# Second mixer of a two-block network: context normalised beside the q blocks, squares by the bank, one front step for a pair of instructions, kv loaded ahead

## The chip, the cores and the metric

The kernel is one program on 1 core of one Trainium2 chip. Times are device microseconds of that core, and the metric is the median over repeated executions of the program. The profile is one execution recorded by the hardware profiler; its times count from its first instruction. PE is TensorE, PEld its weight loads, DVE VectorE, ACT ScalarE, POOL GpSimd and SP SyncE.

## The reference

Two residual blocks work on 1024 tokens of width 1024. The first (dilated attention, a conformer convolution and a gated MLP) is not touched. The second has 256 context tokens and a modulation row, and mixes tokens by a gated delta rule beside a pooling branch. What bears on the change, cut:

```python
h = rms_norm_2(x, g_pre_mix_2) * (1 + scale) + shift        # and the same for ctx_2
q, k, v, z, gates, pool = split(h @ w_in_2)                 # q of the tokens; k, v of tokens and context
q, k, v = silu(depthwise_conv(., width 5))                  # along the tokens, each 128 columns by themselves
q, k = l2_normalize(split_heads(.))                         # 4 heads of 128; q scaled by 128 ** -0.5
# gated delta rule, chunks of 64, both directions, context first:
S_t = exp(g_t) S_{t-1} (I - beta_t k_t k_t^T) + beta_t k_t v_t^T;   o_t = S_t^T q_t
x = x + gate * rms_norm_2(concat(rms(o) * silu(z), pooled) @ w_out_2, g_post_mix_2)
```

In chunked form each tile of 128 tokens needs the inverse of a unit lower triangular matrix for each head and direction. The kernel gets it from 16-wide diagonal blocks, solved by forward substitution, and two doubling levels.

## The kernel before

A planner writes all work down as steps (`add`), and a program for each engine then issues its part of every step in that order, with waits on semaphores. Independent work stands in `streams`: lists of generators. `pump` takes the next step of one stream in turn, `finish_background` pumps until all are empty, `next_slot` pumps until a ring's buffer is free. The order of the steps is the order on every engine's queue, so a waiting instruction holds up all that stands behind it on that engine.

*second_projections.* The norm stream (`norm_steps`) normalises the two context tiles and then token tiles 4 to 7 while TensorE projects z for the first half's tokens; then twelve column blocks of 128 follow (j = 0 to 3 q, 4 to 7 k, 8 to 11 v), each with up to three parts: first half's tokens, second half's tokens and, from j = 4, the context. fp32 products are made of three products of rounded high and low halves (names in `_hi`, `_lo`, `whi`, `wlo`). ScalarE brings a part from its PSUM bank to the `pad` row, VectorE makes the five taps (L2533, L2539), ScalarE the silu (L2193), TensorE turns the tiles into a bank of four (L1855). For q and k the columns are normalised there: `qkv_square` (L2204: four squares with an accumulator), `qkv_root` (L2212, L2524), `qkv_scale` (L2208: four copies with a factor) and a store. ScalarE also splits each weight block (L2061), VectorE makes its low part (L2297). `pump(3)` after each part moves the steps of earlier blocks on. `pooling` makes boxes beside them from j = 3.

*delta_rule.* Five batches q hold two tiles in each direction d. `front` makes, for each job (a batch's tile and direction), the decayed triangle A (L2612), the products of the keys, `lower` (L2620), then `pack`: a mask on GpSimd (L1815), a reduce on VectorE (L2626) and a store of the diagonal blocks. `substitute` loads four packs at once (M), makes their sign (L2640, L2641), solves rows 1 to 15 in groups (L2650, L2653, two instructions for each row), copies XT (L2658), stores, and loads the blocks for each tile (`inner_load`, Tc and Wc). `prepare` makes a tile: `expand` on GpSimd (L1823 W and T, L1825 kbe, L1826 kv), two levels (L1830 C, L2668), `prep_wu`, `prep_decay` (L2266 E), `prep_mask`, `prep_attn` (L2684 attnT). `recur` carries the state. All are streams with one step for each turn, so the two directions' tiles run in rounds, eight for a tile of tokens and seven for one of context. Each direction has one kv buffer, read last by kdec (L1835) in `prep_wu`; the load of kv stands in `expand`.

*second_mix_outputs.* `modulated_row` loads a row of weights, spreads a modulation row over the partitions (L2507) and multiplies the two (L2511); it is made twice, for `mix_post` and `post`. The stream `rows(0)` then brings pooled columns (L2282 mix_hi on ScalarE, L2708 mix_lo on VectorE) and normed outputs (L2713 to L2727, L2423) of the first four tiles to the form that the output projection reads.

Of the kernel before, what the change touches and what calls it, by code (L numbers as in the profile page):

```python
# [152 lines left out]
class Plan:  # L153
# [879 lines left out]
    def modulated_row(self, row, spread, gain, index, free):  # L1033
        self.add("row_load", src=broadcast(gain, D), dst=row[:, :], free=latest(free), sem=f"in_row{index}")
        landed = self.count(f"in_row{index}", 16)
        st = self.add("row_spread", "row", dve=1, dst=spread[:, :, :], free=latest(free), ready=self.mod_ready,
                      src=self.mod[:, index * KD:(index + 1) * KD, 0].unsqueeze(2).to_broadcast([P, KD, P]))
        spread_done = st.dve_done
        for h in range(2):
            b, bank_free = self.take()  # L1040
            cols = slice(h * HALF, (h + 1) * HALF)
            st = self.add("row_gain", "row", dve=1, bank=self.bank[b], bank_free=bank_free, full=self.full(b),
                          spread=[spread[:, 4 * h + k, :] for k in range(4)], spread_done=spread_done, landed=landed,
                          row=row[:, cols])
            self.release(b, st.dve_done)
        return [st.dve_done]

    def second_projections(self, free, x2):
# [7 lines left out]
        def project_z(half):  # L1056
# [11 lines left out]
            for q in blocks:  # L1068
# [3 lines left out]
        late = []  # L1072
        self.streams = [[
            self.norm_steps(lambda t: (P, a["ctx_2"][0, t * P:(t + 1) * P, :], t * P, ()), range(CT), c[0], c[1],
                            self.mix_gain[:, 1, :], self.mod[:, 0:KD, 1], self.work, free, self.mix_gain_ready, late),
# [3 lines left out]
        project_z(0)  # L1079
        self.finish_background()  # L1080
        ready = latest(ready, late)
# [11 lines left out]
        work, boxes = [], []  # L1093
        self.streams = [work, boxes]
        pool_step = self.pooling(x, ready, free)

        def convolve(j, i, pad, acc, put):
# [13 lines left out]
            for t0 in range(0, len(tiles), 4) if j < 8 else ():  # L1111
                part = tiles[t0:t0 + 4]
                b, bank_free = self.take()
                held.append(b)
                one = self.add("qkv_square", "qkv", act=len(part), bank=self.bank[b], bank_free=bank_free, full=self.full(b),
                               pieces=[acc[:, t:t + P] for t in part], silu=silu, free=row_free, width=width,
                               squares=[(row[:, t0 + k, :], self.bank[b][:, k * P:(k + 1) * P], norms[r][:, t0 + k:t0 + k + 1])
                                        for k in range(len(part))])
                yield
            if held:  # L1120
                st = self.add("qkv_root", "qkv", act=1, dve=1, root=norms[r][:, 0:len(tiles)], squared=one.act_done,
                              bias=tiny[:, 1:2] if j < 4 else tiny[:, 0:1], tiny_ready=tiny_ready)
                root_done = st.dve_done
                yield
            for n, b in enumerate(held):
                t0 = 4 * n
                st = self.add("qkv_scale", "qkv", act=len(tiles[t0:t0 + 4]), root_done=root_done,
                              scaled=[(row[:, t0 + k, :], self.bank[b][:, k * P:(k + 1) * P], norms[r][:, t0 + k:t0 + k + 1])
                                      for k in range(len(tiles[t0:t0 + 4]))])
                self.release(b, st.act_done)  # L1130
                yield
# [11 lines left out]
            self.add("qkv_store", src=row[:, 0:n, :], ready=st.act_done, out=f"out_rows{r}",  # L1143
# [3 lines left out]
        for j in range(12):  # L1147
            i, (pad, acc), pad_free = self.next_slot(ring)
            block = self.weights_take("qkv")
            parts = [(x[0], slice(0, HALF), 2), (x[1], slice(0, HALF), 2 + HALF)] + \  # L1150
                ([(c, slice(0, CTX), C0)] if j >= 4 else [])
            for src, sl, at in parts:
                n = sl.stop - sl.start
                b, st = self.project("qkv", "qkv", n, self.column_terms(block, src, KD, sl), [block.ready, ready], act=1,
                                     dst=pad[:, at:at + n], free=pad_free)
                self.release(b, st.act_done)
# [10 lines left out]
        flipped = pad[0:4 * DH, 0:S + CTX]  # L1167
        for src, sl, at in ((x[0], slice(0, HALF), 0), (x[1], slice(0, HALF), HALF), (c, slice(0, CTX), S)):
# [112 lines left out]
    def delta_rule(self, free):  # L1281
# [93 lines left out]
        def front():  # L1375
# [17 lines left out]

            for n, (q, slot, d, t) in enumerate(jobs):
# [4 lines left out]
                if n + 1 < len(jobs) and len(begun) == n + 1 and not lower.busy():  # L1399
                    begin()  # L1400
# [4 lines left out]
                one = self.add("lower", "front", dve=4, L=L, decayed=decayed, ready=latest(self.gates_ready),  # L1405
                               bank=self.bank[b2], bank_free=f2, full=self.full(b2), turned=turned_ready[t],
                               kT=[kT[:, t, h * P:(h + 1) * P] for h in range(DH)],
                               beta=[self.beta[:, t, DH * d + h:DH * d + h + 1] for h in range(DH)])
# [4 lines left out]
                st = self.add("pack", "front", pool=1, dve=1, L=L, lower=one.dve_done, masked=masked, masked_free=latest(masked_free),  # L1413
                              own=own[:, :].unsqueeze(1).unsqueeze(3).to_broadcast([P, DH, NB, BLK]), consts=consts, pack=pack[:, :, :],
                              pack_free=latest(pack_free), out=f"out_pack{j}",
                              target=s["blocks"][q, 0, slot].rearrange("h b (r c) -> (b r) h c", c=BLK))
                masked_free = [st.dve_done]
                token = self.count(f"out_pack{j}", 16)
                packed.free[j] = [token]
                written[q].append(token)  # L1420
# [37 lines left out]
        def prepare(d, t):  # L1458
            while t not in inners[d]:
                yield  # L1460
# [6 lines left out]
            i, kvt, kv_free = kv[d].next()  # L1467
            landed = self.count(f"in_kv{d}", 16)
# [3 lines left out]
            one = self.add("expand", g, pool=4, sem=g, m=m, free=latest(mfree), src=s["qkv"][t, :, DW:3 * DW], kv=kvt[:, :],  # L1472
                           kv_sem=f"in_kv{d}", kv_free=latest(kv_free, self.qkv_stored), landed=landed, k3=k3, v3=v3, c_landed=c_landed,
# [117 lines left out]
    def second_mix_outputs(self, free, o_sb, x2):  # L1591
# [8 lines left out]
        gain_ready = self.modulated_row(gain, spread, a["g_post_mix_2"], 2, free)  # L1600
        self.post_ready = self.modulated_row(self.post, spread, a["g_post_ffn_2"], 5,
                                             latest(free, gain_ready, self.total(*[f"bank{b}" for b in range(8)])))
# [38 lines left out]
        self.streams = [[rows(0, ready[0])]]  # L1641
# [18 lines left out]
def sync_program(sp, plan, sems):  # L1660
    w = Once(sp, sems)
    for st in plan.steps:
# [67 lines left out]
        elif kind == "expand":  # L1730
# [107 lines left out]
def tensor_program(pe, plan, sems):  # L1838
# [19 lines left out]
    for st in plan.steps:  # L1858
# [124 lines left out]
        elif kind == "lower":  # L1983
# [66 lines left out]
def scalar_program(act, plan, sems):  # L2050
    w = Once(act, sems)
    for st in plan.steps:
# [146 lines left out]
        elif kind == "qkv_square":  # L2199
# [3 lines left out]
            for dst, y, total in st.squares:  # L2203
                act.activation(dst, y, ACT.Square, scale=st.width ** 0.5, accum_out=total).then_inc(sems["qkv_act"], 1)  # L2204
        elif kind == "qkv_scale":
            w.wait_ge(*st.root_done)
            for dst, y, root in st.scaled:
                act.activation(dst, y, ACT.Copy, scale=root).then_inc(sems["qkv_act"], 1)  # L2208
        elif kind == "qkv_root":
            w.wait_ge(*st.squared)  # L2210
# [77 lines left out]
def vector_program(dve, plan, sems):  # L2288
    w = Once(dve, sems)
    for st in plan.steps:  # L2290
# [660 lines left out]
```

## Time and profile before

| | us |
|---|---|
| median of 3 runs | 4305.19 |
| lowest and highest | 4304.44, 4306.77 |
| the profiled execution | 4311.44 |
| its span, first to last instruction | 4309.6 |
| PE busy in the span | 3712.2 |
| VectorE busy | 1972.2 |
| ScalarE busy | 1251.3 |
| GpSimd busy | 298.4 |

Busy time counts an engine's instructions without their waits; the mean granted clock of TensorE was 0.919 of full speed. The part that the diff touches lies between 2331 and 3500 us: second_projections to 2742, delta_rule to 3279, second_mix_outputs behind it.

### The profile page before, as it was taken

What the parts mean: (1) busy time and instruction counts of PE and PEld (TensorE: products, weight loads), DVE (VectorE), ACT (ScalarE), POOL (GpSimd) and SP (SyncE); (2) the same over time, 40 slices, a digit from 0 to 9 for tenths busy, and PEclk for the clock granted to TensorE, in tenths of its full rate; (3) what the DMA queues carried; (4) which work ended last, traced back from release to release, by engine and by line L of the source; (5) the groups of instructions that cost most, each with busy time, mean ns of one, the idle gap of its engine ahead of it and who ended that gap; (6) DMA issues with size and microseconds to landing.
All of it is one profiled execution on the core that took longest, in us unless ns stands there. A gap on an engine that the chain in (4) does not pass through costs nothing.

```text
span 4309.6 us, 44218 instructions
## 1 busy us (share of the span) xinstructions
PE 3712.2 (86%) x17841; PEld 3044.9 (71%) x17841; DVE 1972.2 (46%) x3406; ACT 1251.3 (29%) x2062; POOL 298.4 (7%) x374
## 2 busy tenths in 40 slices
PE   7799999898578999999998678576785689999998
PEld 5577877777365788888876566465775568877876
DVE  5654243444564533333343545444555544444542
ACT  3133232233323322322232443221121222223321
POOL 1000000000000000000000000034331000000000
PEclk9889898899789999999999899788897899999999
DMA  3512111111243533333333211211112332233322
GB/s 110 88 52 64 43 56 57 48 51 57 79 162 121 187 133 127 142 113 132 117 118 114 70 66 56 71 57 40 28 37 75 111 98 79 82 116 125 98 91 76
DMA packets 147920, 382.05 MB, mean 89 GB/s; under 512 B 46734, under 2 KB 49539, under 8 KB 147716
## 3 DMA queue, kind: packets, MB, share of 16 engines
q1 hardware_dynamic: 125204, 305.07, 21.7%
q0 software_dynamic: 22512, 74.14, 5.9%
q8 instruction: 142, 2.33, 0.2%
q14 instruction: 62, 0.51, 0.0%
HBM read 325.07 MB, written 54.07 MB: 88 GB/s over the span
## 4 chain that ended last, share of the span: by engine, by line
PE 51%; DVE 10%; DMA 4%; ACT 4%; issue 3%; POOL 2%; POOLq 0%; SPq 0%; DVEq 0%; ACTq 0%
PE bank L1844 32%; PE bank L1925 12%; PE bank L1849 4%; DMA scratch_x<-x 1%; DVE acc L2539 1%; PE bank L1855 1%; DVE wlo L2297 1%; ACT whi L2061 1%; DMA x<-scratch_x 1%; DMA conv<-scratch_conv 1%; DVE prod L2650 0%; DVE X L2653 0%; PE bank L1913 0%; PE bank L1941 0%; PE bank L1940 0%
## 5 line engine op out<-in xcount | busy, mean ns | idle before, releaser
L2297 DVE TENSOR_TENSOR wlo<-raw,whi 128x1024 fp32r<-128x1024 f32 (+1 forms) x421 | 504.2, 1202 | 979.5 <-ACT whi L2061 977.6
L1844 PE MATMUL bank<-half_hi,whi 128*128 128x512 f32 x1672 | 667.8, 399 | 16.8 <-DVE h_lo L2327 8.9
L1844 PE MATMUL bank<-half_hi,wlo 128*128 128x512 f32 x1672 | 664.0, 397 | 0.0
L1844 PE MATMUL bank<-half_lo,whi 128*128 128x512 f32 x1672 | 663.0, 397 | 0.0
L2061 ACT ACTIVATE whi<-raw 128x1024 fp32r<-128x1024 f32 (+1 forms) x421 | 433.9, 1036 | 572.0 <-PE bank L1925 273.1
L1844 PE MATMUL bank<-h_hi,whi 128*128 128x512 f32 x1032 | 420.7, 408 | 3.0 <-DVE h_lo L2423 1.6
L1844 PE MATMUL bank<-h_hi,wlo 128*128 128x512 f32 x1032 | 412.7, 400 | 0.0
L1844 PE MATMUL bank<-h_lo,whi 128*128 128x512 f32 x1032 | 411.7, 399 | 0.0
L1844 PEld LDWEIGHTS bank<-half_hi,whi 128*128 128x128 f32 x1672 | 316.3, 189 | 91.3 <-issue 19.3
L1844 PEld LDWEIGHTS bank<-half_lo,whi 128*128 128x128 f32 x1672 | 316.6, 189 | 74.8 <-issue 0.5
L1844 PEld LDWEIGHTS bank<-half_hi,wlo 128*128 128x128 f32 x1672 | 315.6, 189 | 72.7
L2364 DVE SCALAR_TENSOR_TENSOR conv<-u,vec,conv 128x1024 f32<-128x1024 f32 x240 | 307.9, 1283 | 6.3
L1925 PE MATMUL bank<-whi,a_hi 128*128 128x512 f32 x640 | 257.4, 402 | 12.5 <-issue 12.5
L1925 PE MATMUL bank<-whi,a_lo 128*128 128x512 f32 x640 | 254.7, 398 | 0.0
L1925 PE MATMUL bank<-wlo,a_hi 128*128 128x512 f32 x640 | 254.7, 398 | 0.0
L1844 PEld LDWEIGHTS bank<-h_hi,whi 128*128 128x128 f32 x1032 | 199.0, 193 | 49.2 <-issue 3.7
L1844 PEld LDWEIGHTS bank<-h_hi,wlo 128*128 128x128 f32 x1032 | 198.0, 192 | 45.8
L1844 PEld LDWEIGHTS bank<-h_lo,whi 128*128 128x128 f32 x1032 | 198.7, 193 | 43.4 <-issue 0.5
L1844 PE MATMUL bank<-v,turned 128*128 128x65 f32 x560 | 102.5, 335 | 65.6 <-ACT turned L2118 65.1
L1925 PEld LDWEIGHTS bank<-whi,a_hi 128*128 128x128 f32 x640 | 121.3, 190 | 41.4 <-issue 13.4
L1844 PEld LDWEIGHTS bank<-v,turned 128*128 128x128 f32 x560 | 94.9, 250 | 78.5 <-ACT turned L2118 77.8
L1925 PEld LDWEIGHTS bank<-wlo,a_hi 128*128 128x128 f32 x640 | 121.4, 190 | 29.5
(378 smaller groups left out, 5436.3 us busy)
## 6 DMA issues: line engine op xcount, KB each, us to landing
raw<-in_t_ffn_in_dram SPq DMA_DIRECT2D x88, 512.0 KB, 4.5
raw<-in_t_up_dram SPq DMA_DIRECT2D x88, 512.0 KB, 3.5
raw<-in_t_mod_dram SPq DMA_DIRECT2D x48, 512.0 KB, 3.6
raw<-in_t_ffn_out_dram SPq DMA_DIRECT2D x44, 512.0 KB, 3.6
raw<-in_t_down_dram SPq DMA_DIRECT2D x44, 512.0 KB, 3.5
raw<-in_t_glu_dram SPq DMA_DIRECT2D x32, 512.0 KB, 3.5
raw<-in_t_qk_dram SPq DMA_DIRECT2D x24, 512.0 KB, 3.5
scratch_x<-x POOLq DMA_DIRECT2D x24, 512.0 KB, 4.8
```

Source lines behind the costliest of these rows:

```text
L1844: done = pe.matmul(out, lhsT, rhs, start=n == 0, stop=n == len(terms) - 1)
L1849: done = pe.matmul(bank[:, h * P:(h + 1) * P], lhsT, rhs, start=True, stop=True)
L1855: done = pe.transpose(bank[:width, n * P:n * P + rows], piece, ident[:rows, :rows])
L1925: done = pe.matmul(st.banks[t][:, :], a, b, start=st.first and n == 0, stop=st.last and n == len(terms) - 1)
L2061: act.activation(st.hi, st.raw, ACT.Copy).then_inc(sems["weight_act"], 1)
L2297: dve.tensor_tensor(st.lo, st.raw, st.hi.bitcast(F32), ALU.subtract).then_inc(sems["weight_dve"], 1)
L2364: dve.scalar_tensor_tensor(st.acc, src, weight, st.acc, ALU.mult, ALU.add).then_inc(done, 1)
L2539: dve.scalar_tensor_tensor(st.acc, src, weight, st.acc, ALU.mult, ALU.add).then_inc(done, 1)
```

## The change

- The context's norm steps are a stream of their own beside the q blocks. The first half's tokens of j = 0 and j = 1 are projected before the norm stream has ended, each with `pump(2)`; the context's parts (from j = 4) and the gates wait for `late_ctx`. The pads are cleared before z is projected. `pooling` starts at j = 3, once the context's stream is empty.
- `qkv_square` is one ACT square over the bank and one DVE reduce; `qkv_scale` is one DVE product of the bank with the broadcast roots.
- `front` makes one step of a job: the key products (`lower_square`), the next job's `begin`, `lower`, and the pack of the job before (that of a batch's fourth job at once). Four steps of it stand before the loop, not eight.
- `substitute` waits two steps behind its load, not four, and solves in three groups, not four.
- `kv_load` is a step of its own at the start of `prepare`, ahead of the wait for the inner blocks.
- The two `modulated_row` calls are a stream beside `rows(0)`.

```diff
-    def modulated_row(self, row, spread, gain, index, free):
+    def modulated_row(self, row, spread, gain, index, free, done):
...
+        yield
         for h in range(2):
...
             self.release(b, st.dve_done)
-        return [st.dve_done]
+            yield
+        done.append(st.dve_done)
...
-        project_z(0)
-        self.finish_background()
-        ready = latest(ready, late)
...
+        project_z(0)
+        for j in range(2):
+            begin(j)
+            part(j, x[0], slice(0, HALF), 2, first)
+            self.pump(2)
+        self.finish_background()
+        ready = latest(ready, late)
+        self.streams = [work, boxes, context]
...
-                one = self.add("qkv_square", "qkv", act=len(part), bank=self.bank[b], bank_free=bank_free, full=self.full(b),
+                one = self.add("qkv_square", "qkv", act=1, dve=1, bank=self.bank[b], bank_free=bank_free, full=self.full(b),
...
+                st = self.add("qkv_scale", "qkv", dve=1, root_done=root_done, dst=row[:, 4 * k:4 * k + n, :],
+                              y=self.bank[b][:, 0:n * P].rearrange("p (t c) -> p t c", c=P),
+                              root=norms[r][:, 4 * k:4 * k + n].unsqueeze(2).to_broadcast([P, n, P]))
...
         for j in range(12):
...
+            if j not in begun:
+                begin(j)
+            if j == POOL_AFTER[0]:
+                while context:
+                    self.pump()
+                pool_step = self.pooling(x, ready, free)
+            i, (pad, acc), pad_free, block = begun[j]
+            if j > 1:
+                st = part(j, x[0], slice(0, HALF), 2, ready)
+                self.pump(3)
+            st = part(j, x[1], slice(0, HALF), 2 + HALF, ready)
+            self.pump(3)
+            if j >= 4:
+                st = part(j, c, slice(0, CTX), C0, late_ctx)
                 self.pump(3)
...
+                st = self.add("lower_square", bank=self.bank[b2], bank_free=f2, full=self.full(b2), turned=turned_ready[t],
+                              kT=[kT[:, t, h * P:(h + 1) * P] for h in range(DH)])
+                if n + 1 < len(jobs) and len(begun) == n + 1 and not lower.busy():
+                    begin()
                 one = self.add("lower", "front", dve=4, L=L, decayed=decayed, ready=latest(self.gates_ready),
...
-                yield
-                j, pack, pack_free = packed.next()
...
+                if made:
+                    pack(*made)
+                made = (q, slot, L, one.dve_done)
+                if slot == 3:
+                    pack(*made)
+                    made = None
                 yield
...
-                for _ in range(4 if q else 1):
+                for _ in range(2 if q else 1):
                     yield
...
-                for rows in ((1, 2, 3, 4, 5, 6), (7, 8, 9, 10), (11, 12, 13), (14, 15)):
+                for rows in ((1, 2, 3, 4, 5, 6, 7, 8), (9, 10, 11, 12), (13, 14, 15)):
...
         def prepare(d, t):
+            i, kvt, kv_free = kv[d].next()
+            self.add("kv_load", src=s["qkv"][t, :, DW:3 * DW], kv=kvt[:, :], kv_sem=f"in_kv{d}",
+                     kv_free=latest(kv_free, self.qkv_stored))
+            landed = self.count(f"in_kv{d}", 16)
             while t not in inners[d]:
                 yield
...
-        for work, n in ((turning, 2), (making, 2 * 4), (solving, 1), (turning, 2), (solving, 1)):
+        for work, n in ((turning, 2), (making, 4), (solving, 1), (turning, 2), (solving, 1)):
...
-        self.streams = [[rows(0, ready[0])]]
+        self.streams = [[rows(0, ready[0])], [modulated_rows()]]
...
-            for dst, y, total in st.squares:
-                act.activation(dst, y, ACT.Square, scale=st.width ** 0.5, accum_out=total).then_inc(sems["qkv_act"], 1)
-        elif kind == "qkv_scale":
-            w.wait_ge(*st.root_done)
-            for dst, y, root in st.scaled:
-                act.activation(dst, y, ACT.Copy, scale=root).then_inc(sems["qkv_act"], 1)
+            act.activation(st.square.rearrange("p t c -> p (t c)"), st.y, ACT.Square, scale=st.width ** 0.5).then_inc(sems["qkv_act"], 1)
...
+        elif kind == "qkv_square":
+            w.wait_ge("qkv_act", st.act + 1)
+            dve.tensor_reduce(st.total, st.square, AX.X, ALU.add).then_inc(sems["qkv_dve"], 1)
+        elif kind == "qkv_scale":
+            w.wait_ge(*st.root_done)
+            dve.tensor_tensor(st.dst, st.y, st.root, ALU.mult).then_inc(sems["qkv_dve"], 1)
```

## Rows read from the trace of the kernel before

**Rows 1.** Windows: stretch, length, busy us of each engine (instructions), clock, DMA share, GB/s
```profile
2440.00:2640.00 200.00, 165.63 (x771) 135.80 (x770) 98.83 (x85) 94.79 (x273) 9.49 (x11) 0.93 0.20 65
...
2742.00:2800.00 58.00, 23.45 (x104) 21.61 (x104) 23.47 (x69) 8.16 (x13) 4.23 (x4) 0.62 0.16 47
...
2926.00:3270.00 344.00, 277.20 (x2068) 249.51 (x2069) 184.17 (x419) 67.51 (x113) 122.64 (x113) 0.90 0.11 29
```

**Rows 2.** Timeline of PE, 2390 to 2436: start, length, line, operation, idle before and releaser
```profile
2408.62 0.76 PE L1844 MATMUL bank<-half_hi,whi 128*128 128x512 f32 x1 [8.91 <-DVE h_lo L2327]
...
2413.02 0.63 PE L1844 MATMUL bank<-half_lo,whi 128*128 128x512 f32 x1
2413.45 0.63 PE L1844 MATMUL bank<-half_hi,wlo 128*128 128x512 f32 x1
```

**Rows 3.** Windows of that start
```profile
2408.60:2413.80 5.20, 5.18 (x12) 4.12 (x13) 0.00 (x0) 0.00 (x0) 0.00 (x0) 0.50 0.01 2
```

**Rows 4.** Timeline of DVE, 2380 to 2436
```profile
2390.49 0.69 DVE L2322 TENSOR_TENSOR bank<-bank,mix_gain 128x512 f32<-128x512 f32 x1
...
2393.19 0.69 DVE L2322 TENSOR_TENSOR bank<-bank,mix_gain 128x512 f32<-128x512 f32 x1
...
2397.60 0.69 DVE L2322 TENSOR_TENSOR bank<-bank,mix_gain 128x512 f32<-128x512 f32 x1
...
2425.96 5.25 DVE L2539 SCALAR_TENSOR_TENSOR acc<-pad,vec,acc 128x1024 f32<-128x1024 f32 x4
```

**Rows 5.** Timeline of DVE, 2750 to 2790
```profile
2756.36 1.13 DVE L2620 SCALAR_TENSOR_TENSOR L<-bank,beta,L 128x128 f32<-128x128 f32 x4 [4.37 <-PE bank L1849]
...
2759.58 0.68 DVE L2612 TENSOR_TENSOR A<-tri,decay 128x512 f32<-128x512 f32 x1
2764.14 1.13 DVE L2620 SCALAR_TENSOR_TENSOR L<-bank,beta,L 128x128 f32<-128x128 f32 x4 [3.88 <-PE bank L1849]
```

**Rows 6.** Timeline of POOL, 2895 to 2935
```profile
2911.77 1.05 POOL L1823 TENSOR_TENSOR W<-Wc,own 128x512 f32<-128x512 f32 x1 [13.68 <-DMA Wc<-scratch_blocks]
...
2917.91 1.04 POOL L1825 TENSOR_TENSOR kbe<-kv,bcol 128x512 f32<-128x512 f32 x1 [4.08 <-DMA kv<-scratch_qkv]
```

**Rows 7.** Timeline of ACT, 2870 to 2912
```profile
2887.05 0.60 ACT L2266 ACTIVATE E<-bank 128x512 f32<-128x512 f32 x1 [3.60 <-PE bank L1844]
```

**Rows 8.** Waits, 2742 to 3270: us in total, times, longest
```profile
POOL kbe L1825 <- DMA kv<-scratch_qkv: 19.8, 5, 6.3
```

**Rows 9.** Timeline of DVE, 3275 to 3330
```profile
3285.88 1.29 DVE L2511 TENSOR_TENSOR mix_post<-bank,mix_post 128x512 f32<-128x512 f32 x2 [5.96 <-DMA mix_post<-in_g_post_mix_dram]
...
3291.23 1.29 DVE L2511 TENSOR_TENSOR post<-bank,post 128x512 f32<-128x512 f32 x2 [3.34 <-DMA post<-in_g_post_ffn_dram]
3292.44 0.68 DVE L2708 TENSOR_TENSOR mix_lo<-prow,mix_hi 128x512 fp32r<-128x512 f32 x1
...
3299.25 0.69 DVE L2423 TENSOR_TENSOR mix_lo<-bank,mix_hi 128x512 fp32r<-128x512 f32 x1 [1.83 <-ACT mix_hi L2127]
```

**Rows 10.** Timeline of ACT, 3278 to 3300
```profile
3282.38 0.63 ACT L2282 ACTIVATE mix_hi<-prow 128x512 fp32r<-128x512 f32 x1 [20.87 <-DMA prow<-scratch_pooled]
```

**Rows 11.** Groups of instructions, 2450 to 2640: busy us, mean ns, idle before
```profile
L2208 ACT ACTIVATE rows<-bank,qnorm 128x128 f32<-128x128 f32 x64 | 17.7, 388 | 1.4 <-DVE qnorm L2524 1.4
...
L2204 ACT ACTIVATE rows<-bank 128x128 f32<-128x128 f32 x56 | 14.6, 298 | 3.2 <-PE bank L1855 3.2
L2204 ACT ACTIVATION_READ_ACCUMULATOR rows<-bank 128x1 f32 x56 | 12.8, 230 | 0.0
```

**Rows 12.** Timeline of DVE, 2840 to 2912
```profile
2881.55 1.16 DVE L2641 TENSOR_SCALAR N<-M 64x256 f32<-64x256 f32 x1
...
2885.02 0.21 DVE L2653 TENSOR_REDUCE X<-prod 128x6 f32<-128x36 f32 x1
...
2906.68 0.37 DVE L2658 COPY XT<-X 128x256 f32<-128x256 f32 x1
```

**Rows 13.** Groups of DVE instructions, 2742 to 3270, shapes apart
```profile
L2641 DVE TENSOR_SCALAR N<-M 64x256 f32<-64x256 f32 x5 | 2.6, 529 | 0.2
```

More of the change, by code:

```diff
@@ L1070, in project_z @@
             self.prefetch()
[L1072 removed]
+        first, late, late_ctx = list(ready), [], []
+        context = [self.norm_steps(lambda t: (P, a["ctx_2"][0, t * P:(t + 1) * P, :], t * P, ()), range(CT), c[0], c[1],
+                                   self.mix_gain[:, 1, :], self.mod[:, 0:KD, 1], self.work, free, self.mix_gain_ready, late_ctx)]
         self.streams = [[
[L1074 to L1075 removed]
             self.norm_steps(lambda t: (P, s["x2"][t * P:(t + 1) * P, :], t * P - HALF, x2[t]), range(4, 8),
@@ L1092, in second_projections, with begin, part @@
             ring.free[i] = [st.dve_done]
-        work, boxes = [], []
-        self.streams = [work, boxes]
-        pool_step = self.pooling(x, ready, free)
+        work, boxes, begun = [], [], {}
+        def begin(j):
+            begun[j] = (*self.next_slot(ring), self.weights_take("qkv"))
+        def part(j, src, sl, at, ready):
+            i, (pad, acc), pad_free, block = begun[j]
+            n = sl.stop - sl.start
+            b, st = self.project("qkv", "qkv", n, self.column_terms(block, src, KD, sl), [block.ready, ready], act=1,
+                                 dst=pad[:, at:at + n], free=pad_free)
+            self.release(b, st.act_done)
+            return st
+        project_z(0)
[6 more added lines that the diff above has]
+        self.streams = [work, boxes, context]
         def convolve(j, i, pad, acc, put):
@@ L1114, in convolve @@
                 held.append(b)
-                one = self.add("qkv_square", "qkv", act=len(part), bank=self.bank[b], bank_free=bank_free, full=self.full(b),
+                n = len(part)
+                one = self.add("qkv_square", "qkv", act=1, dve=1, bank=self.bank[b], bank_free=bank_free, full=self.full(b),
                                pieces=[acc[:, t:t + P] for t in part], silu=silu, free=row_free, width=width,
-                               squares=[(row[:, t0 + k, :], self.bank[b][:, k * P:(k + 1) * P], norms[r][:, t0 + k:t0 + k + 1])
-                                        for k in range(len(part))])
+                               y=self.bank[b][:, 0:n * P], square=row[:, t0:t0 + n, :], total=norms[r][:, t0:t0 + n])
                 yield
             if held:
-                st = self.add("qkv_root", "qkv", act=1, dve=1, root=norms[r][:, 0:len(tiles)], squared=one.act_done,
+                st = self.add("qkv_root", "qkv", act=1, dve=1, root=norms[r][:, 0:len(tiles)], summed=one.dve_done,
                               bias=tiny[:, 1:2] if j < 4 else tiny[:, 0:1], tiny_ready=tiny_ready)
@@ L1124, in convolve @@
                 yield
[L1125 to L1130, printed above, removed]
+            for k, b in enumerate(held):
+                n = len(tiles[4 * k:4 * k + 4])
+                st = self.add("qkv_scale", "qkv", dve=1, root_done=root_done, dst=row[:, 4 * k:4 * k + n, :],
+                              y=self.bank[b][:, 0:n * P].rearrange("p (t c) -> p t c", c=P),
+                              root=norms[r][:, 4 * k:4 * k + n].unsqueeze(2).to_broadcast([P, n, P]))
+                scaled = st.dve_done
+                self.release(b, st.dve_done)
                 yield
@@ L1147, in second_projections @@
         for j in range(12):
[L1148 to L1156, printed above, removed]
+            if j not in begun:
[4 more added lines that the diff above has]
+                pool_step = self.pooling(x, ready, free)
+            i, (pad, acc), pad_free, block = begun[j]
+            if j > 1:
[5 more added lines that the diff above has]
+                st = part(j, c, slice(0, CTX), C0, late_ctx)
                 self.pump(3)
@@ L1392, in begin, with pack @@
                 begun.append((i, L, st.act_done))
+            def pack(q, slot, L, done):
+                nonlocal masked_free
+                j, packed_tile, pack_free = packed.next()
+                st = self.add("pack", "front", pool=1, dve=1, L=L, lower=done, masked=masked, masked_free=latest(masked_free),
+                              own=own[:, :].unsqueeze(1).unsqueeze(3).to_broadcast([P, DH, NB, BLK]), consts=consts,
+                              pack=packed_tile[:, :, :], pack_free=latest(pack_free), out=f"out_pack{j}",
+                              target=s["blocks"][q, 0, slot].rearrange("h b (r c) -> (b r) h c", c=BLK))
+                masked_free = [st.dve_done]
+                token = self.count(f"out_pack{j}", 16)
+                packed.free[j] = [token]
+                written[q].append(token)
+            made = None
             for n, (q, slot, d, t) in enumerate(jobs):
@@ L1404, in front @@
                 b2, f2 = self.take()
+                st = self.add("lower_square", bank=self.bank[b2], bank_free=f2, full=self.full(b2), turned=turned_ready[t],
+                              kT=[kT[:, t, h * P:(h + 1) * P] for h in range(DH)])
+                if n + 1 < len(jobs) and len(begun) == n + 1 and not lower.busy():
+                    begin()
                 one = self.add("lower", "front", dve=4, L=L, decayed=decayed, ready=latest(self.gates_ready),
-                               bank=self.bank[b2], bank_free=f2, full=self.full(b2), turned=turned_ready[t],
-                               kT=[kT[:, t, h * P:(h + 1) * P] for h in range(DH)],
-                               beta=[self.beta[:, t, DH * d + h:DH * d + h + 1] for h in range(DH)])
+                               bank=self.bank[b2], full=st.full, beta=[self.beta[:, t, DH * d + h:DH * d + h + 1] for h in range(DH)])
                 self.release(b2, one.dve_done)
                 lowers[d][t] = (i, L, one.dve_done)
-                yield
-                j, pack, pack_free = packed.next()
[L1413 to L1420, printed above, removed]
+                if made:
[3 more added lines that the diff above has]
+                    pack(*made)
+                    made = None
                 yield
@@ L1729, in sync_program @@
                 sp.dma_start(tile, src).then_inc(sems[st.sem], 16)
-        elif kind == "expand":
+        elif kind == "kv_load":
             for token in st.kv_free:
@@ L1982, in tensor_program @@
             heads(st.bank, [(st.A[:, h, :], st.strict) for h in range(DH)]).then_inc(sems[st.full[0]], 1)
-        elif kind == "lower":
+        elif kind == "lower_square":
             w.wait_ge(*st.turned)
```

20 lines of the change are left out of this document (9 added, 11 removed).

## The prediction

> **What bounds the kernel now.** I read the windows first: all that the diff touches lies in the stretch from 2331 to 3500 us of the span; the rest keeps its order. In the stretch of the q, k and v blocks TensorE is busy 165.6 of 200 us at a granted clock of 0.93, so little is to be had there; VectorE has 98.8 and ScalarE 94.8 us of work in it. Before the solver's loop TensorE is busy 23.5 of 58 us at 0.62, and through the loop VectorE and GpSimd are idle half and two thirds of the time [rows 1]: what counts there is which wait ends last.
>
> The second view is TensorE's timeline at the start of the q blocks. It waits 8.91 us for the last half of a normalised tile and then starts at a granted clock of 0.50, its lower level (1.2 GHz), with 0.43 us from one matmul to the next [rows 2, 3]. VectorE's timeline shows why: tiles are normalised one after another, 7.1 us for one (2390.49 to 2397.60), two halves of 2.7 us in each [rows 4], and the two context tiles stand in this row ahead of the four token tiles.
>
> The third view is VectorE ahead of the solver's loop. Each job of the front is one serial chain, and the next one's lower stands 7.78 us behind the last one's (2756.36 to 2764.14) [rows 5]. The fourth is GpSimd's timeline, since GpSimd expands each tile: the second batch starts at 2911.77, after 13.68 us in which it waits for the load of the substituted blocks, and its third operation waits 4.08 us more for kv [rows 6]. The tile before had its last decay (E on ScalarE) at 2887.05 [rows 7]. Over the loop GpSimd waits for kv five times, 19.8 us [rows 8]. The last view is VectorE behind the solver: it stands 5.96 and 3.34 us for two rows of weights, and all pooled tiles stand behind these, the first at 3292.44 [rows 9], though ScalarE had its half begun at 3282.38 [rows 10].
>
> **The change part by part.** The sums are against the profiled execution, 4311.44 us, which stands 6.25 us above the median of the runs, 4305.19.
>
> *Context beside the q blocks.* Without two tiles of 7 us or more the first q block with second-half tokens can start 14 to 17 us earlier, and two half blocks stand even before. But the context's four halves, 10.8 us on VectorE, now run against the first convolution, whose four taps alone take 5.25 us [rows 4], and the first block's turns wait for the silu behind it. I follow the plan's order by hand and find the third q block's start some 3 us before where it was, then at the lower clock: TensorE's freed time comes back as one idle stretch of some 12 us. So between 0 and -17; I take -2, since VectorE's chain and not TensorE's sets that point.
>
> *Squares per bank.* For a full bank ScalarE loses four squares with their accumulator reads and four scalings (0.298, 0.230 and 0.388 us each, 3.66 us) [rows 11] and gets one 512-wide square, 0.60 us as the 512-wide E [rows 7]. VectorE gets a reduce and a product; its 512-wide operations on a bank take 0.69 us [rows 4, 9], and I take that for both. There are 16 full and 4 half banks: some -55 us on ScalarE, +25 on VectorE, spread over the stage. In the blocks without context the chain of turns, squares, root and convolution gains about what it loses; behind them ScalarE's 2.2 us of scaling no longer stands before the next weight split. I take -1. Bounds for both edits together: -17 (all that is freed stays) to +20 (nearly every reduce and product falls on the chain). Taken: -3.
>
> *One front step per pair.* Between a lower's end (2757.49) and the next A at 2759.58 lie mask and reduce, 2.1 us; then A, 0.68, and 3.88 us in which TensorE makes two passes of eight heads [rows 5]. The squares of a job now stand ahead of A, and the mask and the reduce of the job before come behind the lower. This takes 2.1 and about 1.9 us (half of 3.88) out of three periods: -12. Bounds: -6 (mask and reduce alone leave the chain) to -15.
>
> *Substitution in three groups, two rounds after its load.* For the second batch VectorE begins the sign's second half at 2881.55 and ends the substitution with XT at 2906.68 [rows 12]; the blocks' loads stand behind that. In the plan's rounds the four packs are complete two rounds sooner, the sign two rounds after that, the store one: five rounds. The loop has eight tiles of eight rounds from 2911.77 to some 3270, so 5.6 us a round and 28 us in all. The tile could have begun when E was done, at 2887.65, and began at 2911.77 [rows 6, 7]: -24. Bounds: -13.7 (only the idle time) and -24.
>
> In the other batches the groups cost something. Sign and first group (rows 1 to 8) now stand ahead of the first tile's attnT, on which the next expand waits. From 2881.55 to 2885.23 they took 3.7 us for rows 1 to 6, with a sign stretched by 0.79 [rows 12, 13]; with the sign's first half and two more rows some 4.3. Before, I count half of it as covered. So +2.3 in each of three batches, and +1.0 for the second reduce in one step: +10. The later groups fall under the next expand, where VectorE is idle for 8 us. Bounds: 0 (VectorE is busy 184 of 344 us [rows 1]) to +22.
>
> *kv ahead.* The load now stands on SP ahead of the wait for the packs and of the inner loads, and lands under the tile before. SP waits there until the tile before has read its kv (one buffer for each direction), which happens two rounds before that tile's end; behind it on SP stand loads of later use. The first tiles' waits go: 18 of 19.8 us [rows 8]. Cover: those two rounds, about 10 us. Bounds: 0 to -19.8.
>
> *Rows of weights as a stream.* The first pooled tile can start at about 3283.0, when ScalarE's half is done, instead of 3292.44 [rows 9, 10]. Two gains take 1.29 us each, and a spread 0.7 (from the first gains' end at 3287.17 to the next wait, 3.34 us ahead of 3291.23), 4.0 together; VectorE's idle time in a tile is 1.83 [rows 9], so two to three of the four tiles hide them, but for 1.3 us of bad fit: -8. Bounds: -5.5 to -9.4.
>
> **Sum:** -3 - 12 - 24 + 10 - 18 - 8 = -55: 4256.4 in a profile, and with the 6.25 taken off **4250 us** in the median.
>
> **The rivals.** *A, the solver's loop gives back.* GpSimd and VectorE may hold each other up: the sign's second half took 1.16 us once and 0.529 in the mean of five, so 0.37 in the other four [rows 12, 13]. Seven products of the later two groups now stand beside eight expands. At 0.4 to 0.8 us for each, four batches lose 11 to 22 us; with kv still late at half its places (9 us) the sum is -24 to -35, a time of 4270 to 4281. The Trainium skill has such a rule (SBUF — State Buffer, section "SBUF: two separate sides"): VectorE and GpSimd share a pair of ports, locked for a whole instruction when VectorE has two SBUF inputs, and the later one waits in full. The trace agrees in kind, with one sign of five stretched by 0.79 us. Chance 0.17.
>
> *B, the projections pay.* Convolution, context and VectorE's 25 us of new work meet in one chain, and the stage ends 20 us later, not 3 sooner: 4273. Against it: ScalarE loses twice what VectorE gets. Chance 0.12.
>
> *C, slower: the clock.* The new idle stretch ahead of the first turns, and such gaps after it, hold TensorE at its lower level in the projections. Each matmul then stands 0.43 us behind the last, and half of that (0.21) is lost [rows 2]. The other terms give 52 us, so some 250 such matmuls eat them (of 771 in the 200 us window [rows 1] and some 500 about it), and from 285 on it is slower by over 0.2%; 320 of them give 4321 in the median. For it: 0.62 ahead of the solver, where gaps are as long. Against it: 0.93 in the stage now, with 34 us of gaps [rows 1]. The Trainium skill speaks against the change in the same way (TensorE: Matmul & The Clock Gate, section "HAM oscillation — how this bites in real kernels"): idle gaps that are long enough throttle the array again, and each restart is cold. The trace agrees with the restart at 2408.62. Chance 0.06.
>
> *D, more is kept.* The start's 17 us stay as well: 4230 to 4236. Chance 0.10. *E, nothing moves:* the waits that go uncover others in the same rounds: about 4300. Chance 0.03.
>
> **How the numbers follow.** The forecast has 0.52, from 4238 to 4265. The range, 4228 to 4282, takes in A, B and D and leaves out C, E and tails. About 0.2%, 8.6 us, is what a measurement of this kernel can tell from no change. Faster: 0.52 + 0.17 + 0.12 + 0.10, less a little for an A that goes on further: 0.89. Same: E and that little, 0.05. Slower: C, 0.06.
>
> **What would show it.** Right: second-half tokens of the first q block on TensorE before 2396, and the third block about where it was; lowers ahead of the loop every 4 us or less; no wait of W for a load in the second batch and none of kbe for kv; the second batch some 36 us earlier; the first pooled lo within a us of its half on ScalarE. Wrong: a granted clock under 0.9 in the stage of the q, k and v blocks (C) or the same clock and a later end (B); a W that waits for attnT more than 5 us longer in each batch, or kv still waited for (A); a sign that waits for its load of M.

## The result and the profile after

The changed kernel took 4279.55 us in the median (4276.69 to 4284.19), the kernel before 4304.81: a ratio of 0.9941, 95% interval 0.9929 to 0.9954. It is faster by some 25 us, where 55 were forecast. Its profiled execution spans 4282.4 us against 4309.6.

I cut both spans at the same events: 2331 us, the start of the front's first lower, of the first expand and of the second batch's first expand, the end of the last state, and the start of the first output matmul. Each line has the stretch, its length, the busy us of PE, PEld, VectorE, ScalarE and GpSimd with their instructions, TensorE's granted clock, the DMA share and GB/s. Windows of the changed kernel:

```profile
2331.00:2744.53 413.53, 315.57 (x1433) 253.31 (x1432) 232.07 (x283) 141.55 (x206) 20.33 (x29) 0.87 0.23 80
2744.53:2777.04 32.51, 10.32 (x72) 9.37 (x71) 19.63 (x57) 4.67 (x8) 5.23 (x5) 0.71 0.25 56
2777.04:2870.35 93.31, 67.51 (x425) 61.10 (x426) 39.43 (x97) 21.17 (x36) 36.84 (x33) 0.77 0.23 66
2870.35:3263.32 392.97, 319.42 (x2218) 280.89 (x2216) 208.48 (x465) 68.67 (x115) 135.20 (x123) 0.89 0.11 28
3263.32:3297.52 34.20, 10.55 (x49) 9.31 (x49) 23.83 (x42) 7.55 (x15) 2.69 (x5) 0.60 0.52 171
```

and of the kernel before:

```profile
2331.00:2756.36 425.36, 319.72 (x1449) 256.15 (x1448) 214.14 (x253) 171.62 (x408) 21.07 (x30) 0.86 0.24 79
2756.36:2804.55 48.19, 14.90 (x64) 13.66 (x64) 20.01 (x57) 4.19 (x7) 4.23 (x5) 0.63 0.17 38
2804.55:2911.77 107.22, 77.77 (x512) 69.43 (x512) 51.61 (x128) 22.05 (x38) 37.80 (x34) 0.83 0.19 56
2911.77:3278.27 366.50, 285.08 (x2128) 256.42 (x2128) 190.33 (x434) 67.51 (x113) 132.79 (x122) 0.89 0.12 31
3278.27:3322.25 43.98, 10.20 (x48) 8.24 (x49) 24.62 (x44) 7.66 (x15) 2.70 (x5) 0.61 0.42 133
```

The second column, the length, gives the account:

| stage | before | after | change | forecast |
|---|---|---|---|---|
| projections | 425.4 | 413.5 | -11.8 | -3 |
| front ahead of the loop | 48.2 | 32.5 | -15.7 | -12 |
| loop to the second batch | 107.2 | 93.3 | -13.9 | -24 |
| loop from there | 366.5 | 393.0 | **+26.5** | -8 (kv -18, groups +10) |
| to the first output matmul | 44.0 | 34.2 | -9.8 | -8 |
| the span behind it | 987.4 | 984.9 | -2.5 | 0 |

Four stages gain 51 us, and one gives half of it back. GpSimd's waits in the loop (2742 to 3330) name the place; its second line answers to [rows 8]:

```profile
POOL W L1861 <- DVE attnT L2723: 46.0, 12, 6.7
POOL kbe L1863 <- DMA kv<-scratch_qkv: 34.4, 7, 8.8
POOL W L1861 <- DMA Wc<-scratch_blocks: 22.2, 1, 22.2
```

The kv load, which was to come ahead, is waited for 34.4 us, seven times, not 19.8 and five times. The second batch's start on GpSimd, which answers to [rows 6], no longer waits for its blocks, and then waits twice for kv:

```profile
2870.35 1.05 POOL L1861 TENSOR_TENSOR W<-Wc,own 128x512 f32<-128x512 f32 x1 [1.83 <-ACT E L2299]
...
2879.77 1.04 POOL L1863 TENSOR_TENSOR kbe<-kv,bcol 128x512 f32<-128x512 f32 x1 [7.36 <-DMA kv<-scratch_qkv]
...
2888.48 1.04 POOL L1863 TENSOR_TENSOR kbe<-kv,bcol 128x512 f32<-128x512 f32 x1 [3.63 <-DMA kv<-scratch_qkv]
```

SP's queue at that place shows why:

```profile
2875.07 0.36 SPq L1753 DMA_DIRECT2D scratch_blocks<-packed  x1
2875.53 0.45 SPq L1771 DMA_DIRECT2D kv<-scratch_qkv  x1
2883.90 0.36 SPq L1753 DMA_DIRECT2D scratch_blocks<-packed  x1
2884.36 0.45 SPq L1771 DMA_DIRECT2D kv<-scratch_qkv  x1
```

Both kv loads leave 0.46 us behind a pack's store. Each store leaves as VectorE's reduce for that pack ends, and the load stands behind it:

```profile
2874.04 1.00 DVE L2665 TENSOR_REDUCE packed<-masked 128x64 f32<-128x512 f32 x1
...
2882.86 1.01 DVE L2665 TENSOR_REDUCE packed<-masked 128x64 f32<-128x512 f32 x1 [2.71 <-POOL masked L1853]
```

The second reduce waits for a mask on GpSimd, and that mask stands on GpSimd behind the kbe that waited for the first kv, so one late load makes the next one late:

```profile
2881.77 1.06 POOL L1853 TENSOR_TENSOR masked<-L,own 128x512 f32<-128x512 f32 x1
```

The kernel before has the same neighbours on SP at its third batch, and one of its two longest waits for kv there:

```profile
3004.13 0.36 SPq L1715 DMA_DIRECT2D scratch_blocks<-packed  x1
3004.59 0.93 SPq L1733 DMA_DIRECT2D kv<-scratch_qkv  x2
```

```profile
3008.64 1.04 POOL L1825 TENSOR_TENSOR kbe<-kv,bcol 128x512 f32<-128x512 f32 x1 [6.27 <-DMA kv<-scratch_qkv]
```

Step by step, `kv_load` is no earlier than it was: it is made when `prepare` gets its first turn, and where the blocks are there already, `expand` is made in the same turn. The plan's order of all steps with the load put back into that turn is the same, line for line.

The order of the steps shows a second thing. In both kernels the solver's loop begins with direction 1's step of a kind a whole round ahead of direction 0's, because of where the turn counter stands. In the kernel before, both directions then wait for the second batch's late blocks, and go on next to each other. In the changed kernel the blocks are there, nobody waits, and the directions stay apart to the end. VectorE's timeline, one tile of the second batch:

```profile
2924.04 0.68 DVE L2723 TENSOR_TENSOR attnT<-Y,bank 128x512 f32<-128x512 f32 x1
...
2926.64 0.55 DVE L2679 TENSOR_SCALAR N<-M 64x256 f32<-64x256 f32 x1
...
2932.66 0.69 DVE L2723 TENSOR_TENSOR attnT<-Y,bank 128x512 f32<-128x512 f32 x1
```

The two attnT are 8.6 us apart with sign and first group between them. In the kernel before the two of this tile stand next to each other:

```profile
2950.37 1.31 DVE L2684 TENSOR_TENSOR attnT<-Y,bank 128x512 f32<-128x512 f32 x2
```

In the other parts the profile is as forecast: the lowers ahead of the loop start 1.9 to 2.6 us apart, not 7.78 [rows 5],

```profile
2744.53 1.13 DVE L2659 SCALAR_TENSOR_TENSOR L<-bank,beta,L 128x128 f32<-128x128 f32 x4 [3.28 <-PE bank L1887]
...
2746.39 1.13 DVE L2659 SCALAR_TENSOR_TENSOR L<-bank,beta,L 128x128 f32<-128x128 f32 x4
...
2748.98 1.12 DVE L2659 SCALAR_TENSOR_TENSOR L<-bank,beta,L 128x128 f32<-128x128 f32 x4
```

and the first pooled tile starts 4.5 us behind the last state, not 14.2 [rows 9], with the first gain in what was idle time:

```profile
3267.81 0.69 DVE L2747 TENSOR_TENSOR mix_lo<-prow,mix_hi 128x512 fp32r<-128x512 f32 x1 [2.85 <-ACT mix_hi L2315]
...
3272.71 0.68 DVE L2544 TENSOR_TENSOR mix_post<-bank,mix_post 128x512 f32<-128x512 f32 x1
3274.63 0.69 DVE L2456 TENSOR_TENSOR mix_lo<-bank,mix_hi 128x512 fp32r<-128x512 f32 x1 [1.24 <-ACT mix_hi L2165]
```

### The profile page after: what moved, and what is told of

Read it like the earlier page. It is cut to its first block and busy times, and to the rows that moved or that the text cites. A ratio compares the mean times of both kernels' runs of the same rounds, so it can differ in the third digit from the quotient of the medians.

```text
span 4282.4 us, 44104 instructions
## 1 busy us (share of the span) xinstructions
PE 3727.2 (87%) x17841; PEld 3056.4 (71%) x17841; DVE 1998.7 (47%) x3446; ACT 1222.5 (29%) x1866; POOL 300.8 (7%) x374
## 5 line engine op out<-in xcount | busy, mean ns | idle before, releaser
L1882 PEld LDWEIGHTS bank<-v,turned 128*128 128x128 f32 x560 | 93.3, 246 | 78.5 <-ACT turned L2156 77.7
```

Source lines behind the costliest of these rows:

```text
L1882: done = pe.matmul(out, lhsT, rhs, start=n == 0, stop=n == len(terms) - 1)
```

## The experiments

Three theories for the +26.5 us. T: the directions run apart. K: the kv loads stand behind the pack stores. S: the substitution's new groups, held up by GpSimd's expands or standing ahead of attnT. "Loop" below is the stretch from the second batch's expand to the last state, 366.5 us before and 393.0 after the change.

**e1, directions together.**

```diff
+        self.turn_of = 420 + 6
         self.streams = [[turning], [making], [solving]] + ...
```

> The changed kernel with the turn counter set to another value ahead of the solver's loop, so that the two directions' steps of one kind stand next to each other; no step is added or taken away. Theory T (the loop loses because the two directions run a round apart, with the sign, the first group and the front's steps between them): the loop's tiles come back from some 52 to some 46 us, 4258 to 4266 us, with the two attnT of a pair 1 to 2 us apart. Theory K (the loss is the kv load, which still stands behind the pack stores): within 4 us of the changed kernel, 4277 to 4284. Theory S (shared port, groups of the substitution beside the expands): the same as K, 4275 to 4285.

4247.39 us (4245.47 to 4250.12); 0.987 of before, 0.9855 to 0.9885. Loop 361.8. One line that adds and takes away no work gives 32 us, and the time is 11 us under T's lowest. GpSimd's waits for kv fall as well, to 15.5 us, so this run alone doesn't part T from K.

**e2, kv early.** The next tile's load stands behind `prep_decay` of the tile before. Directions still apart.

```diff
+        def load_kv(d, t):
...
+            for after in order[d][order[d].index(t) + 1:][:1]:
+                load_kv(d, after)
             if is_x:
```

> The changed kernel with the next tile's kv load put behind prep_decay of the tile before, some two rounds ahead of the packs that it stands behind now; the directions stay a round apart. Theory K: the 34 us of kv waits on GpSimd go, and with them 12 to 20 us: 4260 to 4268. Theory T: the waits go from the list, but the part of them on the chain is small beside the offset: -3 to -10, 4270 to 4277. Theory S: -3 to -10 too.

4253.65 us (4250.03 to 4254.46); 0.9882, 0.9865 to 0.9898. Loop 359.9; the time is 6 us under K's lowest. The waits of GpSimd:

```profile
POOL W L1870 <- DVE attnT L2732: 47.7, 14, 5.0
...
POOL kbe L1872 <- DMA kv<-scratch_qkv: 10.2, 5, 4.1
```

With kv at 10.2 us the loop loses nothing against the kernel before, though the directions are apart. The loop gains 33 us for 24 us less of these waits; that a late kv delays the next pack may be the rest, but no run shows that by itself.

**e3, both.**

> Both edits of e1 and e2. Theory T: 4245 to 4258, the two gains add up, about what was forecast for the change. Theory K: no better than e2, 4260 to 4268. Theory S: 4268 to 4280, with VectorE's substitution products still stretched beside the expands.

4240.61 us (4235.09 to 4241.55); 0.9851, 0.9836 to 0.9866, the fastest version and under the ranges of all three theories. Loop 349.6, GpSimd's waits for kv 7.4. The gains don't add: 31 and 33 us alone, 43 together. So some 21 of e1's 31 us are gained by e2 as well, and e1 lessens the kv wait too: with the directions together both loads leave at one place behind the packs, and at the second batch GpSimd waits for kv once. Distance with kv early (e2 against e3) costs 10 us of loop, 13 in the medians.

**e4, the kernel before with its directions kept apart** (one more `yield` for direction 0 at the second batch).

> The kernel before with one turn given away by direction 0 at the start of its second batch, so that the directions stay a round apart from there on, as they do in the changed kernel; nothing else differs. Theory T: slower by 10 to 20 us, 4315 to 4325. Theories K and S: within 4 us of the kernel before, 4301 to 4309.

4354.84 us (4352.67 to 4359.47); 1.0121, 1.0106 to 1.0136. Slower, as T says, but by 50 us, far more than T's number. GpSimd now waits for the substituted blocks too:

```profile
POOL W L1825 <- DMA Wc<-scratch_blocks: 84.6, 5, 22.9
POOL kbe L1827 <- DMA kv<-scratch_qkv: 24.7, 11, 3.5
```

84.6 us in five waits, where the kernel before has 36.4 in two. So the size doesn't tell of distance alone.

**e5, the old substitution in the changed kernel** (`range(4 if q else 1)`, four groups).

> The changed kernel with the substitution as it was (four steps behind the load, four groups). The blocks of the second batch then come late again, both directions wait for them, and the plan has the directions next to each other from there to the fourth batch. Theory T (being a round apart is the loss): faster than the changed kernel in spite of the later blocks, 4255 to 4270, by tiles of some 46 us behind the second batch's start. Theory S (the new groups and their place are the loss): faster too, but only by the groups, 4268 to 4276. If the early blocks were worth the 24 us forecast and being apart cost nothing: slower, 4290 to 4305.

4282.58 us (4275.83 to 4288.27); no different from the changed kernel, which neither T nor S had. The stages tell why: the loop gets 18.6 us back (374.4), as the directions meet again and GpSimd's waits for kv fall to 13.0 us, and the second batch starts 15.9 us later (109.2 for 93.3). The changed kernel's early blocks and the lost meeting are one edit's two sides.

**e6, the old substitution in e3.**

> The kernel of e3 (aligned, kv early) with the substitution as it was. What the substitution's edit is worth by itself, with the directions aligned on both sides. My forecast's terms, -24 for the earlier blocks and +10 for the groups: slower than e3 by 14, 4250 to 4260. Theory S: faster than e3 by 5 to 12, 4229 to 4236.

4246.66 us (4241.92 to 4260.23), between the two ranges. The profile's stages: 12.7 us later to the second batch, 1.9 more behind it. By these stages the edit is worth some 13 us where the directions stand together. The medians of e6 and e3 are only 6 us apart, with e6's runs over 18 us, so its size is loose. The new groups cost nothing that shows: S falls here. The products of the substitution say so too. In the changed kernel 5 of 75 take over 0.1 us longer than the shortest of their shape, 2.2 us in all; in e3 it is 18 of 75 and 9.9 us, and e3 is the fastest version.

**e7 and e8, the projections' two edits undone in e3, one at a time.** e7 puts the context's steps back ahead of the token tiles (`self.streams = [ahead + [...]]`), e8 the four squares and four scalings on ScalarE.

> The kernel of e3 with the context normalised ahead of the q blocks again and no part projected ahead. My forecast's term is 2 us: 4239 to 4245. If the stage kept most of what the start gained (the projections end 10.7 us sooner in the changed kernel), 6 to 10 us slower than e3, 4246 to 4251, with the third q block starting some 7 us later.

> The kernel of e3 with four squares and four scalings by ScalarE for each bank again. My forecast's term is 1 us: 4239 to 4243. If the squares give the rest of the stage's 10.7 us: 3 to 6 us slower than e3, 4243 to 4248. If VectorE's new work hurts: faster than e3, under 4237.

e7 4248.83 us (4246.96 to 4256.11), e8 4246.85 (4242.42 to 4260.86). The medians say 8 and 6 us. The first lower stands at 2751.9 and 2755.5, against 2740.9 to 2749.5 in the eleven profiles with both edits: against their mean, 2745.0, the edits give 6.8 and 10.5 us, but e8's profile is of its slowest run (4260.86), and a scatter of 8.6 us allows no closer number than 5 to 11 for each.

**e9, the kernel before with the two edits of e3.**

> The kernel before with only the two things that the change lacked: the turn counter set so that the directions stand together from the start, and the kv load behind prep_decay of the tile before. Its directions are together anyhow from the second batch on, so by theory T little comes from the first edit; the kv waits (19.8 us on GpSimd) go: 4285 to 4295. If being apart and kv were the whole of what e3 gained over the kernel before: 4240 to 4260.

4288.08 us (4284.08 to 4293.7); 0.9958, 0.9943 to 0.9973. The two edits give the kernel before 15 us of loop: 351.6, about e3's 349.6. So the change's own edits of the front and substitution are worth 2 us there; their gain lies ahead of it, 15.0 us to the first expand (45.5 for 30.5) and 16.1 to the second batch (104.8 for 88.6).

**e10, the front in two steps in e3**, with the counter at a value at which the directions stand together there.

> The kernel of e3 with the front in two steps for a job again (eight steps of it ahead of the loop), directions together. By my forecast's term 12 us slower than e3, and by the stretch between the first lower and the first expand in the changed kernel (48.2 to 32.5 us) 16: 4251 to 4259. If the front's new step also costs in the loop (pack stores ahead of the kv loads, the sign beside them), less than 10 us slower, 4242 to 4250.

4259.95 us (4258.52 to 4268.04): 19 us slower than e3. 14.9 of it stand ahead of the first expand (45.4 for 30.5), 7.6 between there and the second batch.

**e11 and e12, two more values of the turn counter in the changed kernel** (`420 + 10`, `420 + 28`).

> The changed kernel with another value of the turn counter, one at which direction 0 runs eleven turns (two rounds) behind direction 1 from the second tile on, where the changed kernel has five. Theory T: slower still, 4288 to 4310. Theory K: the kv loads' place decides, not the distance: 4272 to 4290, with kv waits of 20 to 40 us.

> The changed kernel with a third value of the turn counter at which the directions stand together, at another place in the cycle than in e1. Theory T: as e1, 4242 to 4254. If e1 was a lucky order of other steps: 4265 to 4285.

e12 4252.25 us (4248.18 to 4260.72), as e1: not a lucky order. e11 4271.74 (4266.0 to 4275.4): apart by two rounds it is faster than by one, loop 380.7, although kv is waited for 40.7 us in eleven waits. That is at the edge of K's numbers and far from T's. A loss in proportion to distance is refuted.

**e13 and e14, sign and first group one step later**, in the changed kernel and in e3 (`range(3 if q else 1)`).

> The changed kernel with the sign and the first group three steps behind the load of M, not two, so that they no longer stand on VectorE between the two directions' attnT but behind the second; all else as in the changed kernel, directions apart and kv behind the packs. If their place is what is left of the loss: 3 batches by 4 to 6 us, 4260 to 4270. If kv's place is nearly all of it: within 5 us of the changed kernel, 4274 to 4284.

> The kernel of e3 with the same one step more ahead of the sign. There the sign stands ahead of both attnT, on which GpSimd's next expand waits. If it is on the chain there: 3 batches by some 4 us, faster than e3, 4225 to 4234. If its later place beside the expands costs as much (VectorE and GpSimd hold each other up): 4236 to 4246.

4285.04 us (4281.52 to 4292.16) and 4247.65 (4238.38 to 4250.62): no gain in either. The loop of e13 is 5 us shorter than the changed kernel's (387.8), e14's 5 us longer than e3's (354.6). In e13 the second batch comes 4.4 us later (97.7 for 93.3), which takes those 5 us back. So the place of sign and group between the attnT costs 5 us of loop at most, and none shows ahead of them.

## Why the prediction was wrong

*The step that failed* is the term "kv ahead", -18, with its sentence that the load "lands under the tile before". I took the place of `kv_load` in the text of `prepare` for its place in time. A generator's first turn comes only behind the last one's end; where the blocks wait already, load and expand are one turn. Meanwhile the front's new step brings a pack's store into the turns ahead of that one, and SP's queue takes both in order. So the term was +14.6 on GpSimd's waits (34.4 for 19.8), and e2 shows what this place costs in the changed kernel: 33 us of loop. I counted what stood behind the load on SP and not what stood ahead of it, though the trace before showed a pack's store there (3004.13).

*The second failure* is one that no term had. I laid the loop out in rounds with both directions in one round, as the second half of the trace before shows them, and never asked what kept them there. It was the very wait that the change removes [rows 6]. With kv early, e2 against e3, distance costs 10 us. What is not settled: why two rounds apart (e11) lose less than one, and how much of e1's 31 us is distance and how much kv, since each edit lessens the other's wait.

*The early blocks* were right in kind, the wait of 13.68 us for them is gone, but the term of 24 was mis-sized: 13.9 measured, 12.7 by e6. I took E, the last decay on ScalarE, for a fixed point, and it moved. The second batch's first expand now follows its own direction's E at once, but the two E of the tiles before come 92.4 and 98.0 us behind the first expand; in the kernel before they came 78.3 and 82.5 us behind it, the second at 2887.05 [rows 7], the first here:

```profile
2882.85 0.60 ACT L2266 ACTIVATE E<-bank 128x512 f32<-128x512 f32 x1 [0.26 <-PE bank L1844]
```

and in the changed kernel:

```profile
2869.41 0.60 ACT L2299 ACTIVATE E<-bank 128x512 f32<-128x512 f32 x1 [0.26 <-PE bank L1882]
...
2875.07 0.60 ACT L2299 ACTIVATE E<-bank 128x512 f32<-128x512 f32 x1 [0.26 <-PE bank L1882]
```

What makes these context tiles longer stays open: with the old substitution (e6) the two E come 90.3 and 91.1 us behind, with the old front (e10) 90.6 and 91.5. That the second batch starts 41.4 us sooner, near the 36 named as a sign, is luck: the projections gave 9 us more than their term and the blocks 10 less.

*The groups' +10* was wrong: e6 and e14 show no cost, e13 5 us of loop at most. Rival A's time, 4270 to 4281, holds the result, and one of its signs came, kv still waited for, by 34.4 us where it had 9. Its other half did not: the products held up come to 2.2 us, not 11 to 22, and W waits for attnT 46.0 us in all, against 41.7 before. So its time is met by luck. The stretched sign that it starts from reads one tile (M), so it is no case of two inputs; the product in the last section is. The times of rivals D and E were not met.

*The front*, -12, measured -15.7 in the change, and 14.9 by e10: the lowers' period fell to 1.9 to 2.6 us, as nearly the whole of TensorE's 3.88 us left the chain and not half of it. *The rows of weights*, -8, measured -9.8. *The projections*, -3, measured -11.8, and 9.9 in the mean of the eleven profiles against the three with the old projections (before, e4, e9): the size was too small. Where I had the third q block start some 3 us sooner, it started at 2426.99, 7.1 us sooner (2434.08 before). Two of the context's four halves ran on VectorE between 2406.07 and 2411.54, ahead of the first convolution at 2415.64, where I had all four against it; that this is the reason is not shown. The squares, taken as 1 us, gave several us by e8. Rivals B and C are refuted: the stage ends sooner, at a clock of 0.87 against 0.86 in its window; from 2440 to 2640 it was 0.92, against 0.93 [rows 1].

Without the failed terms, the others, -3 - 12 - 24 - 8, come to -47; measured, they come to -51. That these agree is in part luck, since the projections' and the blocks' errors cancel.

## What to carry to other kernels

A wait can be a meeting point: ask of each wait that a change removes which streams it held in step, since a queue shared by turns keeps any offset that nothing takes out, and a counter's start value decided 32 us here. A load is ahead only if nothing that waits stands before it on its queue: print the order of one queue around it and find the store whose producer is late. And a change with several edits is judged stage by stage between the same events; here four of five stages were gains, and the total hid that two small edits (e3) were worth 39 us more.

## What the runs showed of the hardware

In the changed kernel VectorE's first product of the substitution, one element for each partition, took 0.89 us beside a GpSimd operation and 0.16 alone. It ended at 2929.24, and GpSimd's operation, which had started 0.30 us ahead of it, at 2929.23:

```profile
2928.35 0.89 DVE L2689 TENSOR_TENSOR prod<-N,X 128x1 f32<-128x1 f32 x1
...
3142.25 0.16 DVE L2689 TENSOR_TENSOR prod<-N,X 128x1 f32<-128x1 f32 x1
```

```profile
2928.05 1.18 POOL L1864 TENSOR_TENSOR kv<-kv,beta 128x512 f32<-128x512 f32 x1
```

The Trainium skill (SBUF — State Buffer, section "SBUF: two separate sides") states such a full wait for the ports that VectorE, with two SBUF inputs, and GpSimd share. Here the trace agrees: the two ends are 0.01 us apart. Stretched products are not what sets the time here: e3, the fastest version, has more of them than the changed kernel (18 against 5, at e6).

Eleven profiles with the same two projection edits reached the first lower between 2740.9 and 2749.5 us. A difference of a few us in one stage of one profile is not evidence here.
